# Gated delta recurrence: heads of an inverse level in two pairs, k times state at the tile's head, the next tile's products inside the levels

### What does this kernel compute?

```python
A = jnp.where(strict, jnp.einsum('bhnid,bhnjd->bhnij', k_beta, k) * dmask, 0.0)
T = lax.linalg.triangular_solve(eye + A, jnp.broadcast_to(eye, A.shape), left_side=True, lower=True)
u = T @ v_beta
w = T @ (k_beta * jnp.exp(decay)[..., None])
qk = jnp.einsum('bhnid,bhnjd->bhnij', q, k) * dmask
q_dec = q * jnp.exp(decay)[..., None]
k_dec = k * jnp.exp(decay[..., -1:] - decay)[..., None]
def step(S, inp):
    u_n, w_n, qk_n, qd_n, kd_n, gl_n = inp
    v_new = u_n - w_n @ S
    o_n = qd_n @ S + qk_n @ v_new
    S = S * gl_n[..., None, None] + jnp.einsum('bhck,bhcv->bhkv', kd_n, v_new)
    return S, o_n
...
o = o * lax.rsqrt(jnp.mean(o * o, -1, keepdims=True) + RMS_EPS) * norm_g.astype(F32)
```

### Which lines change?

A level is split into `level_P` and `level_X`, and other products are written between the two. The four heads go in two pairs: the two heads of a pair share a bank and one copy, and one addition. k times state moves from the tile's end to behind the first P; its right sides are formed on VectorE after level 0. The scores of the next tile move behind the outputs. The order of ScalarE's and VectorE's lists follows; GpSimd forms the scales of k and of q apart, and folds q's norm into the epsilon of the output's norm (`QE`), with fewer operations. `ada_rows` and `ada_columns` are as before.

```diff
-        lv = lambda t, l, h: (t * LV + l) * HEADS + h
+        PAIRS = HEADS // 2
+        ALL, FIRST2, LAST2 = range(HEADS), range(2), range(2, HEADS)
+        lvp = lambda t, l, p: (t * LV + l) * PAIRS + p
         top = lambda t: LEVELS.index(DEC_SEQ // 2) if t == PTILES else LV - 1
         UP, DOWN = slice(0, HB), slice(HB, P)
+        pair = lambda p: slice(2 * p, 2 * p + 2)
+        p_at = lambda p, rows, i: ps[p][rows, HB * i:HB * i + HB]
+        x_at = lambda p, rows, i, part: ps[p][rows, P + P * i + HB * part:P + P * i + HB * part + HB]
+        kS_of = lambda h: ps[2][:, h * P:(h + 1) * P]
+        V_of = lambda h: ps[2 + h // 2][:, h % 2 * P:(h % 2 + 1) * P]
+        kv_of = lambda h: ps[h // 2][:, h % 2 * P:(h % 2 + 1) * P]
...
+
+            def turn_q(n, heads):
                 pe.wait_ge(on["g_QK"], n)
-                for h in range(HEADS):
+                for h in heads:
                     last = pe.transpose(h4(6)[:, h, :], stg[:, n % 2, q_ + h, :], ident[:])
-                last.then_inc(on["g_T"], 1)
+                if HEADS - 1 in heads:
+                    last.then_inc(on["g_T"], 1)
...
-            def gram(n):
-                pe.wait_ge(on["dec_k"], since("dec_k", 1))
-                pe.wait_ge(on["g_AC"], since("g_AC", n))
-                for h in range(HEADS):
+            def gram(n, p):
+                if p == 0:
+                    pe.wait_ge(on["dec_k"], since("dec_k", 1))
+                    pe.wait_ge(on["g_AC"], since("g_AC", n * 2))
+                for h in range(2 * p, 2 * p + 2):
                     last = pe.matmul(h4(7)[:, h, :], stg[:, n % 2, k_ + h, :], stg[:, n % 2, k_ + h, :], start=True, stop=True)
-                last.then_inc(on["g_KK"], 1)
+                if p == PAIRS - 1:
+                    last.then_inc(on["g_KK"], 1)
...
-            def level(t, l):
+            def level_P(t, l):
 
                 x = t % 2
                 if l == LV - 1:
-                    pe.wait_ge(on["g_AC"], since("g_AC", t + 1))
+                    pe.wait_ge(on["g_AC"], since("g_AC", t * 2 + 2))
                 else:
                     pe.wait_ge(on["g_L"], t * 2 + (2 if l else 1))
                 if l == 0:
                     pe.wait_ge(on["g_X0"], t * 2 + 2)
-                    pe.wait_ge(on["g_R"], t * HEADS)
-                    pe.wait_ge(on["g_S"], t * HEADS)
-                for h in range(HEADS):
+                for p in range(PAIRS):
                     if l:
-                        pe.wait_ge(on["g_X"], lv(t, l - 1, h) + 1)
-                    if l == LV - 1:
-                        last = pe.matmul(ps[h][DOWN, 0:HB], Lc[x][UP, l, h, :], Xc[x][UP, h, 0, :], start=True, stop=True)
-                    else:
+                        pe.wait_ge(on["g_X"], lvp(t, l - 1, p) + 1)
+                    elif t:
+                        pe.wait_ge(on["g_S"], (t - 1) * HEADS + 2 * p + 2)
+                    for i, h in enumerate((2 * p, 2 * p + 1)):
+                        if l == LV - 1:
+                            last = pe.matmul(p_at(p, DOWN, i), Lc[x][UP, l, h, :], Xc[x][UP, h, 0, :], start=True, stop=True)
+                            continue
                         for q in (UP, DOWN):
-                            last = pe.matmul(ps[h][q, 0:HB], Lc[x][q, l, h, :], Xc[x][q, h, 0, :], start=True, stop=True)
+                            last = pe.matmul(p_at(p, q, i), Lc[x][q, l, h, :], Xc[x][q, h, 0, :], start=True, stop=True)
                     last.then_inc(on["g_P"], 1)
-                for h in range(HEADS):
-                    pe.wait_ge(on["g_Pb"], lv(t, l, h) + 1)
-                    if l == LV - 1:
-                        last = pe.matmul(ps[h][UP, P + HB:2 * P], Pb[DOWN, h, 0:HB], Xc[x][DOWN, h, 1, :], start=True, stop=True)
-                    else:
+
+            def level_X(t, l):
+
+                x = t % 2
+                for p in range(PAIRS):
+                    pe.wait_ge(on["g_Pb"], lvp(t, l, p) + 1)
+                    for i, h in enumerate((2 * p, 2 * p + 1)):
+                        if l == LV - 1:
+                            last = pe.matmul(x_at(p, UP, i, 1), Pb[DOWN, h, 0:HB], Xc[x][DOWN, h, 1, :], start=True, stop=True)
+                            continue
                         if l < top(t):
                             for q in (UP, DOWN):
-                                pe.matmul(ps[h][q, P:P + HB], Xc[x][q, h, 1, :], Pb[q, h, 0:HB], start=True, stop=True)
+                                pe.matmul(x_at(p, q, i, 0), Xc[x][q, h, 1, :], Pb[q, h, 0:HB], start=True, stop=True)
                         for q in (UP, DOWN):
-                            last = pe.matmul(ps[h][q, P + HB:2 * P], Pb[q, h, 0:HB], Xc[x][q, h, 1, :], start=True, stop=True)
+                            last = pe.matmul(x_at(p, q, i, 1), Pb[q, h, 0:HB], Xc[x][q, h, 1, :], start=True, stop=True)
                     last.then_inc(on["g_XX"], 1)
 
-            def state(t):
-                x, st = t % 2, state_of(t)
+            def read_state(t):
                 if t == 0:
                     pe.wait_ge(on["g_init"], 5)
                 if t == PTILES:
                     pe.wait_ge(on["s_state"], 32)
                 for h in range(HEADS):
-                    pe.wait_ge(on["g_X"], lv(t, top(t), h) + 1)
-                    pe.matmul(hb(h, 0), stg[:, x, k_ + h, :], Sst[:, st, h, :], start=True, stop=True).then_inc(on["g_kS"], 1)
+                    if t:
+                        pe.wait_ge(on["g_S"], (t - 1) * HEADS + h + 1)
+                    pe.matmul(kS_of(h), stg[:, t % 2, k_ + h, :], Sst[:, state_of(t), h, :], start=True, stop=True).then_inc(on["g_kS"], 1)
+
+            def new_values(t):
                 pe.wait_ge(on["g_Xf"], since("g_Xf", t + 1))
+                pe.wait_ge(on["g_R"], t * HEADS + HEADS)
                 for h in range(HEADS):
-                    pe.wait_ge(on["g_R"], t * HEADS + h + 1)
-                    pe.matmul(hb(h, 3), Xf[x][:, h, :], Rb[:, h, :], start=True, stop=True).then_inc(on["g_V"], 1)
+                    pe.wait_ge(on["g_X"], lvp(t, top(t), h // 2) + 1)
+                    pe.matmul(V_of(h), Xf[t % 2][:, h, :], Rb[:, h, :], start=True, stop=True).then_inc(on["g_V"], 1)
+
+            def outputs(t):
+                x, st = t % 2, state_of(t)
                 pe.wait_ge(on["g_qd"], t + 1)
                 pe.wait_ge(on["g_QK"], t + 1)
                 pe.wait_ge(on["g_mix"], t)
                 pe.wait_ge(on["mod_cols"], ADA0 + t)
                 for h in range(HEADS):
-                    pe.wait_ge(on["g_Vb"], t * HEADS + h + 1)
+                    pe.wait_ge(on["g_Vb"], t * PAIRS + h // 2 + 1)
                     pe.matmul(h4(4)[:, h, :], qd[x][:, h, :], Sst[:, st, h, :], start=True, stop=False)
                     pe.matmul(h4(4)[:, h, :], QK[x][:, h, :], Vb[:, h, :], start=False, stop=True)
-                    pe.matmul(hb(h, 1), kdec[x][:, h, :], Vb[:, h, :], start=True, stop=True).then_inc(on["g_kv"], 1)
+                    pe.matmul(kv_of(h), kdec[x][:, h, :], Vb[:, h, :], start=True, stop=True).then_inc(on["g_kv"], 1)
...
             for t in range(TILES):
                 n, more = t + 1, t + 1 < TILES
-                level(t, 0)
+                level_P(t, 0)
+                read_state(t)
+                level_X(t, 0)
                 if more:
-                    turn_kq(n)
-                level(t, 1)
-                level(t, 2)
+                    turn_k(n)
+                level_P(t, 1)
+                if more:
+                    gram(n, 0)
+                level_X(t, 1)
+                if more:
+                    gram(n, 1)
+                level_P(t, 2)
+                if more:
+                    turn_q(n, FIRST2)
+                level_X(t, 2)
+                if more:
+                    turn_q(n, LAST2)
+                level_P(t, 3)
                 if t:
-                    turn_o(t - 1)
-                level(t, 3)
+                    turn_o(t - 1, FIRST2)
+                level_X(t, 3)
+                if t:
+                    turn_o(t - 1, LAST2)
+                level_P(t, 4)
                 if more:
-                    scores(n)
-                level(t, 4)
+                    turn_v(n, FIRST2)
+                level_X(t, 4)
                 if more:
-                    gram(n)
+                    turn_v(n, LAST2)
+                    level_P(t, 5)
                 if t:
                     ada_columns(t - 1)
                 if more:
-                    level(t, 5)
+                    level_X(t, 5)
                     turn_A(n)
-                    turn_v(n)
-                state(t)
+                new_values(t)
+                outputs(t)
+                if more:
+                    scores(n)
                 if t < PTILES:
                     ada_rows(t)
...
             def keep_P(t, l):
                 rows = DOWN if l == LV - 1 else slice(0, P)
-                for h in range(HEADS):
```

(169 more changed lines are left out.)

6 lines of the change are left out of this document (2 added, 4 removed).

### What does the profiler show before the change?

One profiled execution on the slowest core, in us unless ns is written; L12 is line 12 of the kernel. 1 busy time (PEld: TensorE's weight loads), 2 busy tenths in 40 slices (PEclk: granted clock), 3 DMA queues, 4 the chain that ended last, 5 costly groups with the idle time before them and its releaser, 6 DMA issues.

```text
span 1416.6 us, 29230 instructions
## 1 busy us (share of the span) xinstructions
PE 1365.3 (96%) x10652; PEld 1243.7 (88%) x10652; DVE 948.4 (67%) x1593; ACT 590.8 (42%) x1455; POOL 569.3 (40%) x645
## 2 busy tenths in 40 slices
PE   6999899989989999999999999999999999999997
PEld 4899899988978888888799999999999997887675
DVE  6517786774366666788879656666666567576388
ACT  6524344345566656525544333333333325443220
POOL 4887857771033434233331443432443434000051
PEclk8999999999999999999999999999999999999999
DMA  9431435335364545432133454554444448997794
GB/s 345 124 107 42 113 101 134 104 88 152 98 217 132 164 134 166 139 124 75 67 105 105 135 175 145 163 187 159 131 152 157 149 154 331 357 373 255 266 326 173
DMA packets 184409, 234.64 MB, mean 166 GB/s; under 512 B 17708, under 2 KB 118640, under 8 KB 184304
## 3 DMA queue, kind: packets, MB, share of 16 engines
q1 hardware_dynamic: 180128, 221.36, 48.3%
q10 hardware_dynamic: 4176, 11.89, 2.1%
HBM read 170.29 MB, written 61.73 MB: 164 GB/s over the span
## 4 chain that ended last, share of the span: by engine, by line
PE 61%; DVE 7%; ACT 4%; issue 3%; POOL 1%; DMA 1%; SPq 0%; POOLq 0%; DVEq 0%; ACTq 0%
PE bank L2350 30%; PE bank L2264 11%; PE bank L305 3%; PE bank L1674 2%; PE bank L1128 2%; PE bank L1137 2%; PE bank L1634 2%; PE bank L2281 1%; PE bank L1139 1%; PE bank L1170 1%; ACT hp L1724 1%; PE bank L1161 1%; DVE stat L1757 1%; ACT vp L1275 1%; DVE xt L1792 1%
## 5 line engine op out<-in xcount | busy, mean ns | idle before, releaser
L2264 PE MATMUL bank<-split 128*128 128x512 f32 x924 | 212.3, 390 | 3.0 <-DVE split L2397 2.3
L2264 PEld LDWEIGHTS bank<-split 128*128 128x128 f32 x924 | 172.7, 188 | 44.8 <-DVE split L2393 5.2
L2350 PE MATMUL bank<-Tlo,rh 128*128 128x272 f32 x640 | 184.7, 289 | 0.0
L2350 PE MATMUL bank<-Thi,rh 128*128 128x272 f32 x640 | 184.2, 288 | 0.0
L2350 PE MATMUL bank<-Thi,rl 128*128 128x272 f32 x640 | 184.0, 288 | 0.0
L305 PE MATMUL bank<-hT_hi,whi 128*128 128x384 f32 (+1 forms) x504 | 166.7, 331 | 2.4 <-DVE wlo L295 2.2
L305 PE MATMUL bank<-hT_hi,wlo 128*128 128x384 f32 (+1 forms) x504 | 164.9, 327 | 0.0
L305 PE MATMUL bank<-hT_lo,whi 128*128 128x384 f32 (+1 forms) x504 | 164.8, 327 | 0.0
L2350 PE MATMUL bank<-hT_lo,rh 128*128 128x272 f32 x480 | 138.5, 289 | 0.0
L2350 PE MATMUL bank<-hT_hi,rl 128*128 128x272 f32 x480 | 138.4, 288 | 0.0
L2350 PE MATMUL bank<-hT_hi,rh 128*128 128x272 f32 x480 | 137.9, 287 | 0.0
(11 more groups left out here) (450 smaller groups left out, 3358.3 us busy)
## 6 DMA issues: line engine op xcount, KB each, us to landing
wada<-w_ada SPq DMA_DIRECT2D x12, 2048.0 KB, 9.1
raw<-w_up SPq DMA_DIRECT2D x40, 512.0 KB, 5.0
wsum<-w_down SPq DMA_DIRECT2D x11, 1024.0 KB, 5.6
wt<-wsum SPq DMA_DIRECT2D x11, 1024.0 KB, 4.0
rW<-wt SPq DMA_DIRECT2D x44, 256.0 KB, 6.6
split<-split SPq DMA_DIRECT2D x22, 512.0 KB, 5.2
wraw<-w_in SPq DMA_DIRECT2D x21, 512.0 KB, 4.4
rows<-convrow ACTq DMA_DIRECT2D x16, 577.5 KB, 3.7
```

Source lines behind the costliest of these rows:

```text
L2264: last = pe.matmul(ps[down_bank(q, r)][:], a[:, rows], w, start=(k == 0 and m == 0), stop=(k == KH - 1 and m == 2))
L2350: last = pe.matmul(ps[banks[c]][:, 0:NC], w[:, ks], a, start=(n < 3 and k == 0 and p == 0), stop=(k == 3 and p == 2), skip_group_check=True)
```

### What were the times without the change?

| | |
|---|---|
| Time, median of 3 runs | 1417.9 us (1417.83 to 1418.61) |
| Time of the profiled execution | 1418.34 us |
| Its span in the profile | 1416.6 us |
| Busy: PE, PEld | 1365.3 us (96%), 1243.7 us (88%) |
| Busy: DVE, ACT, POOL | 948.4 us (67%), 590.8 us (42%), 569.3 us (40%) |
| Window 439 to 461 us of the trace, in which one tile falls: busy PE, DVE, ACT, POOL | 21.79, 14.36, 13.40, 7.96 of 22 us |
| Granted TensorE clock in that window | 1.00 |

### Did it help?

Slower: a run takes 1.2% more time than it did.

The changed kernel takes 1435.49 us, the median of 4 runs (1434.67 to 1436.97), against 1418.04 us before (1417.83 to 1418.61): a ratio of 1.0124, 95% interval 1.0106 to 1.0141. It is 17.5 us slower, where 6.5 us were forecast.

The account below looks back on a forecast made before the run. TensorE was taken to pace the recurrence and stay busy behind it; eight tiles, each 0.8 to 1.0 us slower, make 6 to 8 us. The forecast was 1424.5 us, 8 in 10 between 1412 and 1432.

Parts of the forecast that it names:

- TensorE paces the recurrence, and a passage costs 0.31 us: Recurrence: one tile takes 22.55 us on TensorE; an excursion to 128x128 products costs 0.14 us going and 0.17 us back.
- That the passages cost more than the covered copies give: Per tile: seven more excursions add 2.2 us against 1.1 and 0.3 us won, net about 0.8 us slower.
- The copy of P costs 0.19 us a level, 1.1 us a tile: Between a level's halves: first products of the second half take 0.31 us against 0.12; inserted products hide that.
- The strongest way to the other side: Gaps at passages are data waits, so 14 us are won: 1404 us; faster by over 0.2% got 0.22.
- 0.3 us for the wait behind `vp` at the tile's end: Tile's end: k times state no longer fills the wait, and scaling v precedes assembling X on ScalarE: 0.3 us expected.
- the wait that vanishes: Tile's end: ScalarE's 1.15 us on `vp` holds back the new values' copy; what this gives back cancels about the losses there.
- The 0.2 us for the output's transposes: Tile's end: the halves of the output's transpose may wait 0.2 us for VectorE.
- The last tile, with little to insert, adds nothing: Last of the recurrence's tiles: having little to insert, it was to add nothing to the eight tiles' 6 to 8 us.

Follow-up runs that it names:

- the control with 128x128 products: The kernel before with one extra 128x128 product, instead of a 64x64 one, in each of four runs of 128x128 products a tile: 1428.90 us, ratio 1.0068.

### Why the prediction missed the time, point by point

**The main cause.** A tile takes 23.62 us instead of 22.47, 1.15 us more, in each of eight tiles: 9.2 of the 17.5 us. The cause is the joining of heads in pairs. Put alone into the kernel before, it makes a tile 23.85 us, 1.38 us longer, and the kernel 1430.91 us: copies and additions of two heads come later, and TensorE waits. All else in the change together gives back only 0.23 us a tile. The products between a level's two halves do hide the copies, but with them TensorE goes from 64x64 to 128x128 products and back 12 times a tile instead of 5, and a passage there and back costs 0.31 us without any wait for data: one 64x64 product in the middle of each of four runs of 128x128 products made a tile of the kernel before 1.71 us longer, of which 0.48 us are the products themselves. By that price seven more passages are 2.2 us, an estimate, and the covered waits and the rest of the change win 2.4 us, a difference that was not measured alone. The change without the pairs was not run, so whether it would win or lose with one head to a copy is open. Moving all the inserted products behind their levels left the stretch of the levels as long as it was in the changed kernel (13.90 against 13.83 us). The other 8 us are falls of TensorE's clock and the last tile.

- **TensorE paces the recurrence, and a passage costs 0.31 us: right. That the passages cost more than the covered copies give: not what happened.** The Trainium skill, "TensorEngine Tiling (Array Packing)", section Key Properties, says that changing the tiling mode drains the engine; the trace agrees in that the change costs time with nothing to wait for, 0.31 us there and back. But the step foresaw 2.2 us of passages against 1.4 us won, a loss of 0.8 to 1.0 us a tile, and put the pairs at nothing. Measured, the pairs lose 1.38 us and all else wins 0.23 us. That the sum, 1.15 us, lies near the forecast is luck.
- **The copy of P costs 0.19 us a level, 1.1 us a tile: right for the level that was read, too high for the tile, and not what the change had to cover.** In the same tile of the kernel before, the first four instructions of X take 0.31, 0.30, 0.12, 0.25 and 0.30 us in levels 0 to 4, where the following ones take 0.12: together 0.68 us, and nothing in level 2. And the prediction took the price of one head's copy and left out that a pair is coarser. Uncovered, the pairs cost 1.38 us a tile.
- **The strongest way to the other side, that the gaps are data waits: refuted** by the extra 64x64 product, which waits for nothing and still costs its passage.
- **0.3 us for the wait behind `vp` at the tile's end: right in size, wrong in consequence.** With the inverse assembled before v is scaled, a tile takes 23.29 us, 0.33 us less. The step then had it cancelled by the wait that vanishes, and said nothing of the clock. The 0.2 us for the output's transposes, which wait for VectorE, are about 0.1 us in the chain, an estimate: 1.10 us where products of 0.98 us stand. In two of eight tails TensorE worked for about 3 us at 1.2 GHz instead of 2.4, once behind a pause of 0.85 us for this wait, once behind one of 0.06 us. With the order exchanged neither of two kernels' traces shows it in a tail, and the kernel takes 1430.28 us instead of 1435.49; that the order caused the falls is not shown.
- **"The last tile, with little to insert, adds nothing": this is the step that failed most.** It adds 5.12 us of the 17.6 in the trace: 1.1 us for the pairs, about 1.7 us at 1.2 GHz, 2.0 us for ScalarE's first copy of P, which waits for q times its decay that GpSimd forms behind a 1.89 us power, and 0.9 us for the right sides, which VectorE now forms ahead of its next addition; the rest is 0.5 us shorter. The pairs were measured alone. The waits are read from the chains; with GpSimd's two calls exchanged the first was 1.0 us shorter and the tile only 0.60 us.
- **The sum.** Eight tiles at 1.15 us are 9.2 us. The falls of the clock in two tails and in the last tile are 5.0 us, the last tile's other losses 3.4 us. Tile 0 has 1.7 us more of lowered clock at its head, but starts 1.06 us earlier, and one period of the kernel before has 0.6 us of its own (23.08 us). That makes 17.6 us, as in the trace. The 1.7 us at the head of tile 0 aren't the change's: two kernels that have the changed kernel's instructions there, and differ only later, show a deficit of 1.7 and of 3.4 us. So the forecast of 6.5 us missed about 3 us in the eight tiles, and the 5.0 us of clock and the last tile's 3.4 us altogether.

### What carries over to other kernels?

Count the passages between quadrant and full-array products as instructions with a price of their own (0.31 us there and back here); a gap of 0.19 us is not worth filling with a product of the other kind. Joining two heads in one copy saves the copying engine time, but ScalarE had time to spare (13.4 of 22 us busy), and the engine that waits pays for the coarser grain. Compare the granted clock of each stretch before and after, and look at the first and last rounds of a loop by themselves.

### What did the runs show of the hardware that was not expected?

- TensorE can fall to 1.2 GHz for about 3 us in the middle of dense work, and the pause ahead of it doesn't tell when. In the changed kernel it had paused 0.85 us ahead of the fall at 413 us, 0.82 us ahead of the one at 604 us, and 0.06 us ahead of the one at 509 us. With the inverse assembled before v is scaled it paused 1.13 us at 582.4 us, and the clock stayed at 1.00 until 595 us. In the run with the 64x64 products, TensorE paused 1.09 us within a level at 497.2 us (the trace names no cause), the clock was at 0.50 from 501 to 507 us, and that tile took 28.30 us instead of 24.14 to 24.26. The Trainium skill, "TensorE: Matmul & The Clock Gate", section "A second HAM failure mode: psum-queue depth-cycling", tells of frequent short idle spells of TensorE under which the clock swings; that is a kernel of bf16 products. The falls at 413 and 604 us agree with it so far as each followed a short pause; the one at 509 us doesn't.
- The kernel before shows a single period of 23.08 us (505 to 528 us) among ones of 22.4 to 22.6, and the control with 128x128 products one of 23.96 us (487 to 511 us). In each, TensorE stands still once among products of one kind, for 0.38 us at 516.4 us and for 0.37 us between 495 and 496 us, and the trace names nothing that it waits for.
